# Another order of loads and first stages, probabilities turned by TensorE for some pairs, and five output halves kept for the end

## The chip, the cores and the metric

One Trainium2 chip, all 8 cores. Every core computes its own stretch of the sequence and they do not talk to each other. The metric is device time of the slowest core, in microseconds (us), as a median of several runs.

## The reference

One layer of an encoder on x (1, 16384, 1024), in float32. `h` is x under an RMS norm; `w_in` is 1024 x 2304.

```
proj = h @ w_in;  q, k, v, g_a, u_p, g_p = split(proj)      # 512, 128, 128, 512, 512, 512
a = banded_attention(q, k, v, rel_bias, attn_sink) * silu(g_a)
p = multiscale_pool(u_p, pool_w, pool_scale) * silu(g_p)
x = x + rmsnorm(concat([a, p]) @ w_out, post_norm_g)
```

The attention has 8 query heads of 64 and 2 key/value heads. Blocks of 128 queries see 384 keys (their own block, the one before, the one after; |i-j| <= 128), with a bias by bucketed distance and a learned sink logit in the softmax. The pooling takes centred means over 2, 4, 8 and 16 tokens in four groups of 128 channels, subtracts the token and maps each group by a 128 x 128 matrix.

## The kernel before

A core has 2048 tokens of its own and 128 more at each side: 18 tiles e of x, of 128 tokens each (0 to 17), and 16 output tiles t, which are also the query blocks b. Four segments s of 512 tokens group the projections. All names below are kinds of *tokens* (steps) in one list, `ORDER`, which `make_order` (L68) writes at build time by rules. Each of the five programs (`sp_program` L482, `pe_program` L551, `act_program` L682, `dve_program` L757, `pool_program` L851) walks the same list and issues its own part of each step; semaphores tie them. So a step's place in the list sets its place in every engine's queue, DMA issues of SyncE (SP) included, and an engine that waits for one step holds back all steps behind it.

The steps: `xq` squares an x tile on ScalarE, `xr` makes 1/rms on GpSimd, `xs` scales it (VectorE for the first ten tiles, L768), `xt` turns it by eight TensorE transposes (L577) and copies it to `hT` on VectorE (L775). `cast` converts a piece of W_in to bf16, half on ScalarE (L708), half on GpSimd (L872); `wout` does W_out on GpSimd (L890). `k`, `v`, `q`, `u`, `ga`, `gp` are projections of 512 tokens (8 matmuls of 512 columns, L587, L596, L608), copied out by ScalarE; a `gate` step on VectorE (L785) multiplies g by its sigmoid. `wa`, `yt`, `post`, `pp` are the pooling, on GpSimd, VectorE, TensorE and VectorE.

The attention goes by *pairs* (b, c), 64 of them: block b and the heads c and 4 + c. `qk` makes the scores of both heads (L632), VectorE adds bias and takes the maximum (L809, two instructions), ScalarE the exponential with its sum (L746, two). `pt` turns the 128 x 768 probabilities by one DMA transpose that SyncE issues (L533), and `pv` (L648), LAG = 4 rows of the schedule later, multiplies them with v into `ob`. After a block's four pairs, `on` normalizes (L816, L821), and `ot` turns the result (L656) and multiplies it with the gate (L828).

`oh` is one half (512 columns) of an output tile: 8 matmuls of 512 columns (L678), squared by ScalarE (L752); after both halves `sr` on GpSimd makes 1/rms (L882, L884), `of` on VectorE scales the halves into `os` (L847, two instructions), `rs` on GpSimd adds x (L977), and SyncE stores the tile (L509). `os` has two tiles, so `of` of tile t waits for the store of t - 2.

`make_order` starts with a fixed prologue up to the first scores, and then has one row per pair: `qk` of this pair, `pv` of an earlier one, `pt` of the last one, and one or two projection or output groups (`group()`), chosen from `todo` when `ready`. The groups are the filler between the pairs' steps. `k` 1 and `v` 1 stand in the prologue, behind which come the last casts of q's weights.

Loads: `LOADS` holds x tiles, pieces of W_in from the seventh on, W_out and residual tiles in the list's order, through a ring of NSLOT = 6 slots of 512 KB. SyncE issues load i + 6 when it reaches the step that gives back slot i. The first six pieces of W_in go to places of their own (`os`, and the space of W_out). The bias table B is read from a scratch in DRAM by two DMAs (`hk`).

## Time and profile before

| | |
|---|---|
| median of 3 runs | 328.75 us (328.09 to 328.85) |
| the profiled execution | 330.38 us |
| its span on the slowest core (core 3) | 329.3 us |
| spans of the eight cores | 320.3, 325.5, 326.0, 329.3, 326.0, 328.0, 325.8, 320.9 us |
| granted TensorE clock, means of the cores | 0.915 to 0.951 |
| busy: TensorE, ScalarE, VectorE, GpSimd | 80%, 53%, 52%, 46% of the span |
| DMA | 55.4 MB, mean 168 GB/s |

The span is the time from the first to the last instruction of a core. All rows below are from core 3. A matmul that reads 512 columns is one instruction; a row of the timeline merges neighbours of the same kind (x8) and gives, in brackets, how long the engine had been idle and what ended that. The granted clock is the share of 2.4 GHz that TensorE got in a stretch (1.00 or, at the lower of its two levels, 0.50).

### The profile page before, as it was taken

How to read it: one execution, taken by the hardware profiler on the slowest of the kernel's cores; microseconds unless marked ns; L12 is line 12 of the kernel's file. 1: busy time of each engine (PE TensorE's matmuls, PEld its weight loads, DVE VectorE, ACT ScalarE, POOL GpSimd, SP SyncE). 2: the span in 40 equal slices, each digit the busy share in tenths (PEclk: the TensorE clock that was granted, in tenths of full speed). 3: DMA queues.
4: the chain of work that ended last, by engine and by line, in shares of the span. 5: the costliest groups of instructions: out<-in, count | busy, mean ns of one | idle time of the engine just before them, and what ended most of it. 6: DMA issues, size and time to landing. Idle time of an engine off the chain costs nothing.

```text
span 329.3 us, 7154 instructions; the slowest of 8 cores (320.3 to 329.3 us)
## 1 busy us (share of the span) xinstructions
PE 264.9 (80%) x1874; PEld 134.4 (41%) x1874; DVE 171.2 (52%) x432; ACT 174.7 (53%) x453; POOL 151.5 (46%) x202
## 2 busy tenths in 40 slices
PE   0365594399998978998999989899997999994660
PEld 0134442135544432453667546564543444442220
DVE  0251105422557881768765666768674577963111
ACT  2524336437765652786666559476663556561110
POOL 1432323540389563675312667832164843337123
PEclk9999678559999995999999999999998899998777
DMA  6999923977699986299996646997919295944111
GB/s 153 306 316 291 245 107 82 315 219 152 137 238 233 282 196 150 43 211 218 234 174 81 166 82 159 187 293 101 190 22 184 48 201 125 119 121 151 66 64 64
DMA packets 67563, 55.38 MB, mean 168 GB/s; under 512 B 53274, under 2 KB 55836, under 8 KB 67524
## 3 DMA queue, kind: packets, MB, share of 16 engines
q1 hardware_dynamic: 67268, 54.83, 72.4%
q8 instruction: 17, 0.28, 0.4%
q14 instruction: 22, 0.18, 0.3%
q10 hardware_dynamic: 256, 0.09, 0.2%
HBM read 33.92 MB, written 8.40 MB: 129 GB/s over the span
## 4 chain that ended last, share of the span: by engine, by line
PE 53%; issue 11%; DMA 10%; POOL 10%; DVE 6%; ACT 6%; SPq 1%; DVEq 1%; POOLq 0%; ACTq 0%
PE ring L608 22%; PE ring L678 14%; DMA sb_slots<-x_ext 6%; PE sS L632 4%; DMA sb_PT<-sb_P 4%; PE ob L648 3%; PE ring L587 3%; PE ring L596 3%; POOL sb_os L977 3%; ACT sb_P L746 2%; DVE sb_os L847 2%; PE ring L577 2%; DVE sb_sc L809 2%; POOL sb_ta L945 1%; POOL sb_ta L953 1%
## 5 line engine op out<-in xcount | busy, mean ns | idle before, releaser
L608 PE MATMUL ring<-sb_hT,sb_Win_b 128*128 128x512 bf16 (+4 forms) x640 | 126.7, 349 | 7.0 <-DVE sb_hT L775 4.7
L746 ACT ACTIVATE sb_P<-sb_sc,sb_nm 128x385 bf16<-128x385 f32 x128 | 77.9, 609 | 63.8 <-DVE sb_nm L809 53.2
L809 DVE CUSTOM_DVE_ANT_0 sb_sc<-sS,sb_B 128x385 f32<-128x385 f32 x128 | 66.4, 555 | 41.0 <-PE sS L632 24.6
L608 PEld LDWEIGHTS ring<-sb_hT,sb_Win_b 128*128 128x128 bf16 x640 | 56.5, 100 | 56.4 <-issue 14.6
L678 PE MATMUL ring<-sb_Wout_b,sb_G 128*128 128x512 bf16 x256 | 66.3, 410 | 10.7 <-DVE sb_G L828 5.6
L977 POOL TENSOR_TENSOR sb_os<-sb_os,sb_slots 128x1024 f32<-128x1024 f32 x16 | 37.6, 2352 | 13.3 <-DVE sb_os L847 13.3
L678 PEld LDWEIGHTS ring<-sb_Wout_b,sb_G 128*128 128x128 bf16 x256 | 25.2, 104 | 41.6 <-issue 20.5
L847 DVE SCALAR_TENSOR_TENSOR sb_os<-ring,sb_rstd,sb_gpost 128x512 f32<-128x512 f32 x32 | 22.5, 745 | 24.7 <-POOL sb_rstd L884 20.9
L752 ACT ACTIVATE sb_junk<-ring 128x512 bf16<-128x512 f32 x32 | 18.8, 588 | 29.7 <-PE ring L678 29.7
L882 POOL TENSOR_SCALAR sb_r<-sb_ms 128x1 f32<-128x1 f32 x16 | 4.8, 300 | 58.6 <-ACT sb_junk L752 58.4
L945 POOL TENSOR_TENSOR sb_ta<-sb_upT 128x527 f32<-128x527 f32 x16 | 17.4, 1090 | 30.7 <-DVE sb_upT L790 13.4
L768 DVE TENSOR_SCALAR sb_xb<-sb_slots,sb_rstd 128x1024 bf16<-128x1024 f32 x10 | 8.9, 888 | 43.0 <-POOL sb_rstd L878 43.0
L632 PE MATMUL sS<-sb_kT,sb_qT 64*128 64x384 bf16 x128 | 25.8, 334 | 4.9 <-DVE sb_nm L809 4.0
L785 DVE SCALAR_TENSOR_TENSOR sb_G<-sb_tt,ring 128x512 bf16<-128x512 f32 x32 | 21.9, 684 | 14.2 <-ACT sb_tt L728 13.7
L876 POOL TENSOR_SCALAR sb_r<-sb_ms 128x1 f32<-128x1 f32 x18 | 4.5, 250 | 46.8 <-ACT sb_junk L696 46.5
L577 PE MATMUL ring<-sb_ident,sb_xb 128*128 128x128 bf16 x144 | 13.5, 249 | 15.3 <-DVE sb_xb L768 14.6
L648 PE MATMUL ob<-sb_v,sb_PT 128*128 128x64 bf16 x384 | 22.1, 194 | 2.7 <-DMA sb_PT<-sb_P 2.1
L746 ACT ACTIVATION_READ_ACCUMULATOR sb_P<-sb_sc,sb_nm 128x1 f32 x128 | 23.9, 187 | 0.0
L696 ACT ACTIVATE sb_junk<-sb_slots 128x1024 bf16<-128x1024 f32 x18 | 18.9, 1052 | 6.6 <-DMA sb_slots<-x_ext 6.2
L648 PEld LDWEIGHTS ob<-sb_v,sb_PT 128*128 128x128 bf16 x384 | 14.9, 98 | 13.4 <-issue 12.6
L728 ACT ACTIVATE sb_tt<-ring 128x512 f32<-128x512 f32 x32 | 18.5, 582 | 1.9 <-PE ring L608 1.9
L577 PEld LDWEIGHTS ring<-sb_ident,sb_xb 128*128 128x128 bf16 x144 | 10.9, 112 | 20.8 <-issue 19.5
(76 smaller groups left out, 281.7 us busy)
## 6 DMA issues: line engine op xcount, KB each, us to landing
sb_slots<-x_ext SPq DMA_DIRECT2D x34, 512.0 KB, 5.4
y<-sb_os SPq DMA_DIRECT2D x16, 512.0 KB, 5.2
sb_slots<-w_in SPq DMA_DIRECT2D x12, 512.0 KB, 7.3
sb_slots<-w_out SPq DMA_DIRECT2D x8, 512.0 KB, 5.0
sb_Wout_b<-w_in SPq DMA_DIRECT2D x4, 512.0 KB, 15.3
sb_B<-tab_scr SPq DMA_DIRECT2D x2, 768.0 KB, 17.7
sb_os<-w_in SPq DMA_DIRECT2D x2, 512.0 KB, 9.8
sb_PT<-sb_P SPq DMA_TRANSPOSE x64, 4.8
```

The lines of the kernel that those rows point to most:

```text
L577: m = pe.transpose(out=bank_b(tok)[:, dk, :], in_=xb[:, e % 2, dk * 128:(dk + 1) * 128], identity=ident[:])
L608: m = pe.matmul(bank(tok)[:, off:off + m_], lhsT=Win_b[:, dk, wcol:wcol + 128], rhs=hT[:, dk, col:col + m_], start=(dk == 0), stop=(dk == 7))
L632: m = pe.matmul(sS[:, g, 1 - g:385 - g], lhsT=qT[s % 2][64 * g:64 * g + 64, c, (b % 4) * 128:(b % 4 + 1) * 128], rhs=kT[64 * g:64 * g + 64 ...
L648: m = pe.matmul(ob[:, h * 64:(h + 1) * 64], lhsT=PT[:, (n - 1) % (LAG + 1), 3 * g + j, :], rhs=v[:, b + j, 64 * g:64 * g + 64], start=(j = ...
L678: m = pe.matmul(bank(tok), lhsT=lhs, rhs=Wout_b[:, ek, half * 512:(half + 1) * 512], start=(ek == 0), stop=(ek == 7))
L696: act.activation(out=junk[:], in_=slot(("xs", e)), func=AF.Square, scale=1.0 / 32.0, accum_out=ms[:, e:e + 1]).then_inc(sig["act_sq"], 1)
L746: act.activation(out=P[:, (n - 1) % 3, 31 + 385 * g:416 + 385 * g], in_=sc[:, g, :], func=AF.Exp, bias=nm[:, g:g + 1], scale=-1.0, accum_o ...
L785: dve.scalar_tensor_tensor(out=G[s % 2][:, c + (4 if which == "gp" else 0), :], in0=tt[:, (n - 1) % 2, :], scalar=1.0, in1=bank(tok[1:]), ...
L809: dve.tensor_tensor_reduce(out=sc[:, g, :], in0=sS[:, g, 0:385], in1=B[:, 4 * g + c, ::-1], scale=-1.0, scalar=3e38, op0=ALU.add, op1=ALU. ...
L847: dve.scalar_tensor_tensor(out=os_[:, t % 2, cols], in0=bank(("oh", t, half)), scalar=rstd2[:, t:t + 1], in1=gpost[:, cols], op0=ALU.mult, ...
L945: pool.tensor_tensor(out=ta[:, 1:L], in0=u[:, 0:L - 1], in1=u[:, 1:L], op=ALU.add).then_inc(sig["pool_win"], 1)
L977: pool.tensor_tensor(out=os_[:, t % 2, :], in0=os_[:, t % 2, :], in1=slot(tok), op=ALU.add).then_inc(sig["pool_res"], 1)
```

## The change

1. SyncE loads x tiles 0 to 3 ahead of any weight, then the two k/v pieces, tile 4, the four q pieces, tile 5 and at once table B. ScalarE's queue issues the small loads that the first scores need; the others are issued later.
2. The prologue is rewritten: casts 0 and 1 behind tile 3's square, all four casts of q directly behind v 0; k 1 and v 1 leave the prologue and come as the first groups after the first scores, as do tiles 6 and 7. In the first rows `CASTS` says how many pieces are cast.
3. Pairs 1 to 12 and the last 4 (`PE_TURNED`) are turned by six TensorE transposes into a ring bank and copied to `PT` by VectorE, in place of the DMA transpose; the others keep the DMA, as kind `dt`. `PV_STEP` moves the last `pv` steps forward.
4. Of each row the scores now stand ahead of the gates on VectorE.
5. Output halves are no longer taken while at most five groups are left, so five remain for the time after the last scores, where the steps of the last block are laid between them one by one.
6. For tiles 14 and 15 the residual is added by GpSimd in the first half and by VectorE in the second, and each half is stored by itself.

```diff
-    for e in range(6):
-        put(("xq", e), ("xr", e))
-        if e == 4:
-            put(("xt", 3), ("xs", 4), ("k", 0), ("v", 0))
-        else:
-            put(("xs", e))
-            if e:
-                put(("xt", e - 1))
-        if e < 2:
-            cast(1)
-        if e == 3:
-            put(("hk",))
-    cast(2)
-    put(("xt", 5), ("k", 1), ("v", 1))
-    cast(2)
-    put(("bias",))
-    put(("xq", 6), ("xr", 6), ("xs", 6), ("q", 0, 0), ("q", 0, 1), ("xq", 7), ("xr", 7), ("xs", 7), ("xt", 6), ("q", 0, 2), ("q", 0, 3))
-
-    pairs = [(b, c) for b in range(16) for c in range(4)]
-    todo = groups()
-    x_next, x_scale, x_turn = 8, [], [7]
+    def tile(e):
+        put(("xq", e), ("xr", e), ("xs", e))
+
+    tile(0)
+    tile(1)
+    put(("xt", 0))
+    tile(2)
+    put(("xt", 1), ("xq", 3), ("xr", 3))
+    cast(1)
+    put(("xs", 3), ("xt", 2))
+    cast(1)
+    put(("xt", 3), ("xq", 4), ("xr", 4), ("k", 0), ("xs", 4), ("v", 0), ("xt", 4))
+    cast(4)
+    put(("q", 0, 0), ("q", 0, 1))
+    tile(5)
+    put(("q", 0, 2), ("bias",), ("q", 0, 3), ("xt", 5))
+
+    pairs = ALL_PAIRS
+    todo = [("k", 1), ("v", 1)] + groups()
+    x_next, x_scale, x_turn = 6, [], []
...
         if kind == "oh":
-            return placed.get(("ot", s), mark) < mark and placed.get(("pp", s // 4, 3), mark) < mark
+            return placed.get(("ot", s), mark) < mark and placed.get(("pp", s // 4, 3), mark) < mark and (i >= len(pairs) or len(todo) > RESERVE + 2)
...
+    def finish(fresh):
+
+        put(*[("of", t) for t in fresh])
+        put(*[("rs", t) for t in norms])
+        norms[:] = fresh
+
     mark = 0
-    i = 0
-    while i < len(pairs) + LAG or todo or stores or norms or sums:
+    for i, pair in enumerate(pairs):
         mark = len(order)
         fresh, sums = sums, []
-        pair = pairs[i] if i < len(pairs) else None
+        while not (any(("k", k) in placed for k in range(5) if keys_end(k) >= pair[0] + 3) and ("q", pair[0] // 4, 3) in placed):
+            assert group()
+            work -= 1
+        put(("qk",) + pair)
         put(*soon)
         soon.clear()
-        if pair:
-            put(("qk",) + pair)
-        if LAG <= i < len(pairs) + LAG:
-            put(("pv",) + pairs[i - LAG])
-        if 1 <= i < len(pairs) + 1:
-            put(("pt",) + pairs[i - 1])
-        if LAG <= i < len(pairs) + LAG and pairs[i - LAG][1] == 3:
-            put(("on", pairs[i - LAG][0]))
+        for p in pairs:
+            if PV_STEP[p] == i:
+                put(("pv",) + p)
+                if p[1] == 3:
+                    put(("on", p[0]))
+                    blocks.append(p[0])
+        if i:
+            put(("pt" if pairs[i - 1] in PE_TURNED else "dt",) + pairs[i - 1])
...
         work += WORK
-        done = group() if work >= 1 else False
-        work -= done
+        if work >= 1:
+            work -= group()
-        if jobs:
-            cast(2 if i < 2 else 1)
+        cast(CASTS[min(i, len(CASTS) - 1)])
...
-        put(*[("of", t) for t in fresh])
-        norms.extend(fresh)
-        put(*[("rs", t) for t in stores])
-        stores = []
+        finish(fresh)
...
+    mark = len(order)
+    i = len(pairs)
+    assert not (adds or posts or pps or gates or soon), (todo, adds, posts, pps, gates, soon)
+
+    last = [[("pv",) + pairs[-2]], [("pt",) + pairs[-1]], [("pv",) + pairs[-1], ("on", 15)], [("ot", 15)]]
+    while todo or sums or norms:
+        mark = len(order)
+        fresh, sums = sums, []
+        if last:
+            put(*last.pop(0))
+        put(*[("sr", t) for t in fresh])
+        if len(todo) > 2 or not last:
+            group()
+        finish(fresh)
     return order
...
-WORK = 1.5
-LAG = 4
+WORK = 1.6
 APART = (18, 2, 2, 2)
 AHEAD = 10
+CASTS = (0, 1, 1, 2, 1)
+RESERVE = 3
+
+
+
+NPT = 5
+ALL_PAIRS = [(b, c) for b in range(16) for c in range(4)]
+PE_TURNED = ALL_PAIRS[:12] + ALL_PAIRS[-4:]
+PV_STEP = dict(zip(ALL_PAIRS, [i + 4 for i in range(56)] + [60, 60, 61, 62, 63, 63, 64, 64]))
...
+SHARED_RS = (14, 15)
...
         def store(t):
+            if t in SHARED_RS:
+                sp.wait_ge(sig["pool_res"], t + 1)
+                sp.dma_start(out=y_d[t * 128:(t + 1) * 128, 0:512], in_=os_[:, t % 2, 0:512]).then_inc(sig[f"os{t % 2}"], 16)
+                sp.wait_ge(sig["dve_res"], SHARED_RS.index(t) + 1)
+                sp.dma_start(out=y_d[t * 128:(t + 1) * 128, 512:1024], in_=os_[:, t % 2, 512:1024]).then_inc(sig[f"oh{t % 2}"], 16)
+                return
             sp.wait_ge(sig["pool_res"], t + 1)
             sp.dma_start(out=y_d[t * 128:(t + 1) * 128, :], in_=os_[:, t % 2, :]).then_inc(sig[f"os{t % 2}"], 16)
 
-        for i in range(NSLOT - 1):
+        for i in range(4):
             load(i)
-            if i < 2:
-                load_w_in(i, early[i], f"lw{i}")
+        for i in range(2):
+            load_w_in(i, early[i], f"lw{i}")
+        load(4)
         for i in range(2, EARLY):
             load_w_in(i, early[i], f"lw{i}")
-        load(NSLOT - 1)
-        sp.dma_start(out=sinkb[:], in_=bass.AP(sink_d.tensor, 0, [[0, 128], [1, 8]])).then_inc(sig["ld_small"], 16)
-        sp.dma_start(out=mrow1[:], in_=bass.AP(kmask_row_d.tensor, 0, [[0, 1], [EXT - 128, 2], [1, 128]])).then_inc(sig["ld_small"], 16)
-        sp.dma_start(out=mrow[:, 0, :], in_=bass.AP(kmask_row_d.tensor, 120, [[0, 128], [1, 24]])).then_inc(sig["ld_small"], 16)
-        sp.dma_start(out=mrow[:, 1, :], in_=bass.AP(kmask_row_d.tensor, 120 + 1536 + 504, [[0, 128], [1, 24]])).then_inc(sig["ld_small"], 16)
-        sp.dma_start(out=ps[:], in_=ps_d[:, :]).then_inc(sig["ld_small"], 16)
+        load(5)
+        sp.wait_ge(sig["scr"], 16)
+        sp.dma_start(out=B[:, 0:4, 0:384], in_=bass.AP(tab_scr.tensor, 0, [[1, 128], [512, 4], [1, 384]])).then_inc(sig["hank0"], 16)
+        sp.dma_start(out=B[:, 4:8, 1:385], in_=bass.AP(tab_scr.tensor, 4 * 512, [[1, 128], [512, 4], [1, 384]])).then_inc(sig["hank1"], 16)
...
-            if tok[0] == "hk":
-                sp.wait_ge(sig["scr"], 16)
-            if tok[0] == "pt":
-                n = NTH[tok]
+            if tok[0] == "dt":
+                n = PAIR_NO[tok[1:]]
                 sp.wait_ge(sig["act_exp"], 2 * n)
-                if n > LAG + 1:
-                    sp.wait_ge(sig["pe_group"], GROUP[("pv",) + PAIRS[n - LAG - 2]])
-                sp.dma_start_transpose(out=PT[:, (n - 1) % (LAG + 1), :, :], in_=P[:, (n - 1) % 3, 32:800]
-                                       ).then_inc(sig[f"sp_pT{(n - 1) % (LAG + 1)}"], 16)
+                if n > NPT:
+                    sp.wait_ge(sig["pe_group"], GROUP[("pv",) + ALL_PAIRS[n - NPT - 1]])
+                sp.dma_start_transpose(out=PT[:, (n - 1) % NPT, :, :], in_=P[:, (n - 1) % 3, 32:800]).then_inc(sig[TURNED[n][0]], 16)
...
+                    sp.dma_start(out=mrow[:, 0, :], in_=bass.AP(kmask_row_d.tensor, 120, [[0, 128], [1, 24]])).then_inc(sig["ld_small"], 16)
+                    sp.dma_start(out=mrow[:, 1, :], in_=bass.AP(kmask_row_d.tensor, 120 + 1536 + 504, [[0, 128], [1, 24]])).then_inc(sig["ld_small"], 16)
+                    sp.dma_start(out=ps[:], in_=ps_d[:, :]).then_inc(sig["ld_small"], 16)
...
+            elif kind == "pt":
+                n = PAIR_NO[tok[1:]]
+                pe.wait_ge(sig["act_exp"], 2 * n)
+                wait_bank(tok)
+                for j in range(6):
+                    m = pe.transpose(out=bank_b(tok)[:, j, :], in_=P[:, (n - 1) % 3, 32 + j * 128:160 + j * 128], identity=ident[:])
+                m.then_inc(sig["pe_group"], 1)
...
         act = nc.scalar
+        act.dma_start(out=gpre[:], in_=gpre_d[:, :]).then_inc(sig["ld_gpre"], 16)
         act.dma_start(out=relb[:], in_=relb_d[:, :]).then_inc(sig["ld_e"], 16)
         act.dma_start(out=ohs, in_=onehot_d[:, :]).then_inc(sig["ld_e"], 16)
-        act.dma_start(out=gpre[:], in_=gpre_d[:, :]).then_inc(sig["ld_gpre"], 16)
+        act.dma_start(out=sinkb[:], in_=bass.AP(sink_d.tensor, 0, [[0, 128], [1, 8]])).then_inc(sig["ld_sink"], 16)
+        act.dma_start(out=mrow1[:], in_=bass.AP(kmask_row_d.tensor, 0, [[0, 1], [EXT - 128, 2], [1, 128]])).then_inc(sig["ld_sink"], 16)
...
-                        act.wait_ge(sig[f"sp_pT{(n - 4) % (LAG + 1)}"], turned(n - 3))
+                        if ALL_PAIRS[n - 4] in PE_TURNED:
+                            act.wait_ge(sig["pe_group"], GROUP[("pt",) + ALL_PAIRS[n - 4]])
+                        else:
+                            act.wait_ge(sig[TURNED[n - 3][0]], TURNED[n - 3][1])
...
+            elif kind == "pt":
+                n = PAIR_NO[tok[1:]]
+                if n > NPT:
+                    dve.wait_ge(sig["pe_group"], GROUP[("pv",) + ALL_PAIRS[n - NPT - 1]])
+                dve.wait_ge(sig["pe_group"], GROUP[tok])
+                dve.tensor_copy(out=PT[:, (n - 1) % NPT, :, :], in_=bank_b(tok)[:, 0:6, :]).then_inc(sig["dve_pT"], 1)
+            elif kind == "rs" and tok[1] in SHARED_RS:
+                t = tok[1]
+                dve.wait_ge(sig["dve_out"], 2 * t + 2)
+                landed(dve, tok)
+                dve.tensor_tensor(out=os_[:, t % 2, 512:1024], in0=os_[:, t % 2, 512:1024], in1=slot(tok)[:, 512:1024], op=ALU.add).then_inc(sig["dve_res"], 1)
...
-                pool.wait_ge(sig["dve_out"], 2 * t + 2)
+                pool.wait_ge(sig["dve_out"], 2 * t + (1 if t in SHARED_RS else 2))
                 landed(pool, tok)
-                pool.tensor_tensor(out=os_[:, t % 2, :], in0=os_[:, t % 2, :], in1=slot(tok), op=ALU.add).then_inc(sig["pool_res"], 1)
+                n = 512 if t in SHARED_RS else 1024
+                pool.tensor_tensor(out=os_[:, t % 2, 0:n], in0=os_[:, t % 2, 0:n], in1=slot(tok)[:, 0:n], op=ALU.add).then_inc(sig["pool_res"], 1)
```

Two places show what the list does to the queues. The first is ScalarE's queue in the prologue, up to the first q copies. L696 squares an x tile, L713 and L718 copy k and v, L708 casts, L722 copies q. Before:

```order
L696 ACTIVATE sb_junk,sb_ms<-sb_slots 128x1024 x3
L713 CAST sb_kT<-ring 128x512
L718 CAST sb_v<-ring 128x512
L696 ACTIVATE sb_junk,sb_ms<-sb_slots 128x1024
L708 ACTIVATE sb_Win_b<-sb_Wout_b,sb_gpre 128x512 x2
L713 CAST sb_kT<-ring 128x256
L718 CAST sb_v<-ring 128x256
L708 ACTIVATE sb_Win_b<-sb_Wout_b,sb_gpre 128x512 x2
L696 ACTIVATE sb_junk,sb_ms<-sb_slots 128x1024
L722 ACTIVATE sb_qT<-ring 128x512 x2
```

and now, with L742 for the square, L754 for the cast, L759, L764 and L768 for k, v and q:

```order
L742 ACTIVATE sb_junk,sb_ms<-sb_slots 128x1024 x3
L754 ACTIVATE sb_Win_b<-sb_os,sb_gpre 128x256 x4
L742 ACTIVATE sb_junk,sb_ms<-sb_slots 128x1024
L759 CAST sb_kT<-ring 128x512
L764 CAST sb_v<-ring 128x512
L754 ACTIVATE sb_Win_b<-sb_Wout_b,sb_gpre 128x512 x4
L768 ACTIVATE sb_qT<-ring 128x512 x2
L742 ACTIVATE sb_junk,sb_ms<-sb_slots 128x1024
L768 ACTIVATE sb_qT<-ring 128x512 x2
```

All casts of q's four pieces have moved ahead of the second k and v; the casts of the first two pieces stand behind four squares.

The second is TensorE's queue from the scores of the last pair, (15,3), to its end. `ob<-sb_v` is a pv, `ring<-sb_ident,sb_onorm` turns a block's output, x16 with `sb_Wout_b` are two output halves. Before:

```order
L648 MATMUL ob<-sb_v,sb_PT 128x64 x6
L678 MATMUL ring<-sb_Wout_b,sb_G 128x512 x16
L648 MATMUL ob<-sb_v,sb_PT 128x64 x6
L656 MATMUL ring<-sb_ident,sb_onorm 128x128 x4
L648 MATMUL ob<-sb_v,sb_PT 128x64 x6
L678 MATMUL ring<-sb_Wout_b,sb_G 128x512 x16
L648 MATMUL ob<-sb_v,sb_PT 128x64 x12
L656 MATMUL ring<-sb_ident,sb_onorm 128x128 x4
L678 MATMUL ring<-sb_Wout_b,sb_G 128x512 x16
```

and now, where `ring<-sb_ident,sb_P` turns a pair's probabilities:

```order
L692 MATMUL ob<-sb_v,sb_PT 128x64 x12
L679 MATMUL ring<-sb_ident,sb_P 128x128 x6
L700 MATMUL ring<-sb_ident,sb_onorm 128x128 x4
L692 MATMUL ob<-sb_v,sb_PT 128x64 x6
L722 MATMUL ring<-sb_Wout_b,sb_G 128x512 x8
L679 MATMUL ring<-sb_ident,sb_P 128x128 x6
L722 MATMUL ring<-sb_Wout_b,sb_G 128x512 x8
L692 MATMUL ob<-sb_v,sb_PT 128x64 x6
L722 MATMUL ring<-sb_Wout_b,sb_G 128x512 x8
L700 MATMUL ring<-sb_ident,sb_onorm 128x128 x4
L722 MATMUL ring<-sb_Wout_b,sb_G 128x512 x16
```

Before, the two halves of one tile always stood together and the last four behind the waits of blocks 14 and 15; now single halves stand between the turns, pv steps and the block's own turn.

## Rows read from the trace of the kernel before

**Rows 1.** The page: the core's DMA traffic in 40 slices of the span, 8.2 us each.

```profile
GB/s 153 306 316 291 245 107 82 315 219 152 137 238 233 282 196 150 43 211 218 234 174 81 166 82 159 187 293 101 190 22 184 48 201 125 119 121 151 66 64 64
```

**Rows 2.** Stretches: their length, busy time of PE, PEld, DVE, ACT, POOL, granted clock, DMA share, GB/s.

```profile
64.00:122.00 58.00, 55.75 (x380) 25.54 (x380) 31.43 (x87) 34.81 (x86) 30.90 (x46) 0.93 0.95 216
122.00:286.00 164.00, 154.14 (x1178) 80.79 (x1178) 108.09 (x283) 101.28 (x280) 81.00 (x94) 0.97 0.74 150
...
294.00:329.00 35.00, 16.47 (x88) 7.10 (x87) 8.99 (x18) 5.79 (x18) 15.09 (x13) 0.80 0.22 81
```

**Rows 3.** Timeline of ScalarE, TensorE, 29 to 52 us: start, duration, instruction, [idle before it].

```profile
29.20 0.59 ACT L718 CAST sb_v<-ring 128x512 bf16<-128x512 f32 x1 [2.21 <-PE ring L596]
...
39.24 1.33 ACT L708 ACTIVATE sb_Win_b<-sb_Wout_b,sb_gpre 128x512 bf16<-128x512 f32 x2
...
41.04 5.30 PE L608 MATMUL ring<-sb_hT,sb_Win_b 128*128 128x512 bf16 x16 [2.16 <-ACT sb_Win_b L708]
...
51.18 0.32 PE L632 MATMUL sS<-sb_kT,sb_qT 64*128 64x384 bf16 x1 [0.94 <-ACT sb_qT L722]
```

**Rows 4.** Timeline from 54 to 69 us: the load of tile 9, its square, q 1,0.

```profile
54.54 0.34 SPq L497 DMA_DIRECT2D sb_slots<-x_ext  x1
...
60.00 1.06 ACT L696 ACTIVATE sb_junk<-sb_slots 128x1024 bf16<-128x1024 f32 x1 [1.52 <-DMA sb_slots<-x_ext]
...
64.32 3.57 PE L608 MATMUL ring<-sb_hT,sb_Win_b 128*128 128x512 bf16 x8 [4.68 <-DVE sb_hT L775]
```

**Rows 5.** Timeline of TensorE at the first output half.

```profile
125.07 3.15 PE L678 MATMUL ring<-sb_Wout_b,sb_G 128*128 128x512 bf16 x7 [3.58 <-POOL sb_Wout_b L890]
```

**Rows 6.** Timeline from 286 us to the end.

```profile
286.01 0.33 PE L632 MATMUL sS<-sb_kT,sb_qT 64*128 64x384 bf16 x1
...
301.25 1.41 DVE L847 SCALAR_TENSOR_TENSOR sb_os<-ring,sb_rstd,sb_gpost 128x512 f32<-128x512 f32 x2 [3.71 <-DMA y<-sb_os]
...
303.35 5.99 PE L678 MATMUL ring<-sb_Wout_b,sb_G 128*128 128x512 bf16 x16 [4.68 <-DVE sb_G L828]
...
314.16 0.38 PE L656 MATMUL ring<-sb_ident,sb_onorm 128*128 128x128 bf16 x4 [4.47 <-DVE sb_onorm L821]
...
315.44 5.08 PE L678 MATMUL ring<-sb_Wout_b,sb_G 128*128 128x512 bf16 x16 [0.89 <-DVE sb_G L828]
...
322.63 1.41 DVE L847 SCALAR_TENSOR_TENSOR sb_os<-ring,sb_rstd,sb_gpost 128x512 f32<-128x512 f32 x2 [7.56 <-POOL sb_rstd L884]
324.25 2.34 POOL L977 TENSOR_TENSOR sb_os<-sb_os,sb_slots 128x1024 f32<-128x1024 f32 x1 [1.72 <-DVE sb_os L847]
```

**Rows 7.** Chain of waits that ended last: one output half at full clock.

```profile
283.80 1.73 PE ring L678 x8
```

**Rows 8.** Timeline of pair (1,2): scores on TensorE, exponentials on ScalarE.

```profile
83.71 0.34 PE L632 MATMUL sS<-sb_kT,sb_qT 64*128 64x384 bf16 x2
...
85.75 0.60 ACT L746 ACTIVATE sb_P<-sb_sc,sb_nm 128x385 bf16<-128x385 f32 x1
```

**Rows 9.** Timeline: transposes of two x tiles on TensorE.

```profile
18.81 1.01 PE L577 MATMUL ring<-sb_ident,sb_xb 128*128 128x128 bf16 x8 [1.36 <-DVE sb_xb L768]
...
52.02 0.62 PE L577 MATMUL ring<-sb_ident,sb_xb 128*128 128x128 bf16 x8
```

**Rows 10.** Groups of instructions by line and shape: busy time, mean ns of one.

```profile
L809 DVE CUSTOM_DVE_ANT_0 sb_sc<-sS,sb_B 128x385 f32<-128x385 f32 x128 | 66.4, 555 | 41.0 <-PE sS L632 24.6 <-PE sS L635 7.7 <-ACT sb_P L746 7.3
...
L977 POOL TENSOR_TENSOR sb_os<-sb_os,sb_slots 128x1024 f32<-128x1024 f32 x16 | 37.6, 2352 | 13.3 <-DVE sb_os L847 13.3
...
L775 DVE COPY sb_hT<-ring 128x1024 bf16<-128x1024 bf16 x18 | 12.3, 683 | 5.8 <-PE ring L577 5.7
```

**Rows 11.** Timeline: VectorE scaling a tile alone, and beside a cast on GpSimd.

```profile
42.89 0.75 DVE L768 TENSOR_SCALAR sb_xb<-sb_slots,sb_rstd 128x1024 bf16<-128x1024 f32 x1 [7.64 <-POOL sb_rstd L878]
...
49.16 1.79 POOL L872 TENSOR_SCALAR sb_Win_b<-sb_slots,sb_gpre 128x512 bf16<-128x512 f32 x2
49.35 1.06 DVE L768 TENSOR_SCALAR sb_xb<-sb_slots,sb_rstd 128x1024 bf16<-128x1024 f32 x1 [5.71 <-POOL sb_rstd L878]
```

51 lines of the change are left out of this document (26 added, 25 removed).

## The prediction

> **What bounds the kernel now.** I read the busy time of whole stretches first, then three places of the timeline: where the core gets going, where it starts the output product, and where it ends. TensorE is the engine with most to do. From 64 to 286 us it is busy nearly all of the time, 56 of 58 and 154 of 164 us, while in the last 35 us it works only 16.5 [rows 2]. So the middle is bound by TensorE's own work, and whatever adds work there costs its full length; the two ends are chains of waits.
>
> The start: the first q group begins at 41.04 us, having waited 2.16 for ScalarE's cast of its weights. ScalarE had copied v 0 at 29.20 but cast the last q weights only at 39.24, since the copies of k 1 and v 1 stand between; the first scores come at 51.18 [rows 3]. The next q group (q 1,0) starts at 64.32, behind an x tile (9) whose load was issued at 54.54 and which was squared at 60.00 [rows 4]. So the slots of the load ring, given back by casts, set this stretch.
>
> The output product: its first group waited 3.58 us for GpSimd's cast of the last piece of W_out and began at 125.07, so TensorE had arrived at 121.5 [rows 5].
>
> The end: the first scores of pair (15,1) start at 286.01. Afterwards TensorE idles 4.68 us ahead of 303.35, behind a VectorE that itself stood 3.71 us for a store, and 4.47 us ahead of 314.16; two output halves take 5.99 us and, from 315.44, 5.08, for the most part at the half clock, and the last residual starts at 324.25 [rows 6]. At the full clock one half takes 1.73 us [rows 7].
>
> **The change, part by part.**
>
> *Start.* x0 to x3 now load ahead of every weight, and k 0 waits for x3 and casts 0 and 1. I take k 0 as 3 us earlier: x3 was the sixth big transfer and is the fourth, and one of 0.52 MB is about 1.7 us at the 300 GB/s of slices 2 to 4 [rows 1]; bounds 0 and 5. ScalarE then casts all q weights directly behind v 0's copy: that ends at 29.8, less 3, plus 4 pieces at 0.66 (1.33 for two) [rows 3], and q starts at 29.5 instead of 41.04. From q 0,0 to the first scores the work is nearly the same and took 10.1 us, so these come at 39.6 instead of 51.2: **11.6 us earlier**. Table B is issued behind six transfers fewer, so I do not let it wait.
>
> *From the first scores to q 1,0.* Most of that is given back, because more stands in this stretch than before. On ScalarE, counted from the first scores: exponentials of (0,0) to 2.6 [rows 8]; k 1's copy and tile 6's square to 4.1; exponentials (0,1), v 1, cast 6 to 6.9. Only cast 6 gives a slot to x8, which lands 5.4 us later [rows 4], at 12.3; x9's slot comes with cast 7 at 9.8. The square of x8, the exponentials (0,3) and casts 8 and 9 end at 15.8, then tile 9 is squared. From that square's start to q 1,0 it took 4.3 us [rows 4], because VectorE scales tile 9 ahead of copying tile 8, in both orders. That is 20.1; with waits of the issue I take 21, so q 1,0 comes at 60.6, **3.7 us earlier** than 64.3. Bounds: 11.6 earlier (nothing given back) and 3 later (a load comes late).
>
> *Turning by TensorE.* The first 12 pairs and the last 4 lose a DMA transpose and gain six 128x128 transposes on TensorE and one 128x768 copy on VectorE. Eight transposes took 0.62 us at the full clock [rows 9], six are 0.46. The copy is bounded by the 0.68 of the 1024 wide one and by its three quarters, 0.51 [rows 10]; I take 0.55. Four pairs turn before q 1,0, where TensorE idles anyway: free as long as loads set the pace there. Eight fall in the dense stretch: 8 x 0.46 = **3.7 us more**, fully paid. VectorE is busy 31 of 58 us there [rows 2], which covers its 8 x 0.55. Does TensorE stand in front of a transpose for its exponentials? They ended 2.6 us after the scores began [rows 8], while the transpose comes at the earliest after this pair's scores and pv, one group and the next pair's scores and pv, 0.8 + 1.7 + 0.8 = 3.3 us: no wait; bounds 0 and 1 us each. One pair fewer lies between q 1,0 and the output product (14, were 15): 1.0 less. TensorE arrives there at 60.6 + 57.2 + 3.7 - 1.0 = 120.5, instead of 121.5. GpSimd's list from u 1,0 to W_out's last cast is unchanged, and so is TensorE's up to the first output half, so I leave the 3.58 wait: 124.1 instead of 125.1, and one pair (0.6) further on. **Net of the first part: 1.6 us gained.**
>
> *Clock at the start.* Eight transposes at 18.81 took 1.01 us, and others at 52.02 took 0.62 [rows 9]: a stretch of little but transposes ran at half the clock, and q 1,0's group at 64.32 took 3.57 us, also at half [rows 4]. I leave that half clock as it was. The Trainium skill, "TensorE: Matmul & The Clock Gate", Part 4, states that transposes do not count as activity that raises the clock; the trace agrees, and by that rule the twelve early ones gain nothing on q 1,0's clock either.
>
> *Middle.* The same groups in nearly the same rows; on VectorE the scores now stand ahead of the gates. I take 0, bounds -2 and +2.
>
> *End.* Five output halves are held back and fill the gaps between the steps of block 15. At the start of (15,1) nine halves remained; now eight do, so this point comes 1.73 us later against the same work. From it I add up by the new order, with the durations of rows 6 to 10: scores, pv and transpose (15,0) to 1.9; half 12,0 waits for the last pooling product to 3.0, both halves of 12 to 6.5; scores (15,2), pv, transpose (15,1) to 8.1; 13,0 to 9.8; scores (15,3), two pv, transpose (15,2) to 11.5. VectorE is the late one here: it does tile 12's two halves (1.41) ahead of the scores (15,3) (2 x 0.56), then copies (15,2), at 13.0. So pv (15,2) waits 1.3; 13,1 to 14.9; transpose (15,3), 14,0 and pv (15,3) to 17.3; 14,1 to 19.0; the normalization, behind tile 13's 1.41, ends at 19.3; turn and gate product 0.5 each; 15,0 begins at 20.5 and 15,1 ends at 24.0. Square and rstd 2.1 (320.5 to 322.63 before), the split last residual 2.2, and 2.7 from the end of the last add to the end of the span (326.6 to 329.3) [rows 6]: 31.0 us. Before: 329.3 - 286.0 = 43.3. **Gain 43.3 - 1.7 - 31.0 = 10.6 us.** The waits in it are 1.3 us and shorter, so I keep the clock at full; bounds are a gain of 12.5 (no waits) and of 2.
>
> *Last residual.* It was two VectorE halves (1.41) [rows 6], a hop of 0.2 and one add of 2.35 on GpSimd [rows 10], 4.0 in all. Now GpSimd's half (1.18) starts behind the first half and VectorE's behind the second (0.75 at most): 2.2, which is 1.8 saved, already in the 10.6. Against that stands this: VectorE's scaling of a tile took 1.06 instead of 0.75 us when GpSimd cast beside it [rows 11], so the adds may hinder each other; I take 2.2, as 0.3 is small. The Trainium skill, "SBUF — State Buffer", Who interferes with whom, states that a VectorE operation with two SBUF inputs and a GpSimd operation that reads SBUF exclude each other for a whole instruction. By that rule the adds follow one another, 0.95 + 1.18 + 0.75 = 2.9, and the time is 0.7 us longer than the sum says.
>
> **Sum.** 1.6 + 10.6 = 12.2 us. The profiled execution took 330.4 us (span 329.3), so the changed one 318.2. The median of the runs shown, 328.75, is 1.6 lower: 316.6, taken as **316.5**.
>
> **The rivals.**
> *A, the start keeps its gain.* If x8 and x9 come early (no DMA transpose stands among the loads on SyncE in the first twelve pairs), q 1,0 comes up to 11.6 earlier and not 3.7: 316.5 - 7.9 = 308.6; half of it, 312.5. For it: a load is all that q 1,0 hung on [rows 4]. Against: slots are now given back one cast a pair.
> *B, the end at half clock.* The clock fell in the end before [rows 6]. If waits bring it down again, the five held halves take twice their 1.73 us: 316.5 + 8.7 = 325. Against: the waits are now 1.3 us, not 4.5.
> *C, slower than before.* The transpose on TensorE waits for exponentials, and these are queued on ScalarE behind squares that wait for x loads, as at 60.00 [rows 4]; each of the first 12 pairs then holds up TensorE with all groups behind it. It decides from 12.2 / 12 = 1.0 us a pair more than I counted, that is exponentials ending 4.3 us after their scores in all 12; at 1.4 us a pair the time is 316.5 + 17 = 333. Against: 2.6 in the dense stretch [rows 8].
>
> **How the numbers follow.** Forecast 60% (312 to 321), A 17%, B 16%, C 4%, and 3% for losses at both ends that cancel the gain. Together the bounds are: q 1,0 -8 or +7, transposes +8, middle 2, end -2 or +9. The range 309 to 323.5 leaves out the far parts of A and B and all of C, about 2 in 10. This measurement can tell 0.3%, 1.0 us, from no change. Faster 0.94 (forecast, A, B), same 0.02, slower 0.04.
>
> **What would show it.** First scores near 40 us and q 1,0 near 60; the output product from about 124 after a wait of some 3.5; from (15,1)'s scores to the end about 31 us, no idle time of TensorE over 2 us and its clock near 1.00 until the last half; two short last adds. I am wrong if the first scores come after 46, TensorE stands over 5 us in all for exponentials, or the end takes over 36 us.

## The result

The changed kernel takes **324.11 us** (median of 4 runs, 323.11 to 324.39), the kernel before took 328.8 on the same chip: ratio 0.984, 95% interval 0.9821 to 0.986, so 4.7 us faster, where 12.2 were predicted and the range ended at 323.5. In some executions the cores of one die run at a lower clock and take some per cent longer; the medians below count such executions, the ratios and their intervals leave them out. Its profiled execution took 323.96 us, with a span of 322.2 on core 0, the slowest; the other cores lie between 314.2 and 319.8.

The page of the changed kernel: the span, the busy times, the granted clock in 40 slices, the packets, two groups of TensorE and the group of exponentials.

```profile
span 322.2 us, 7359 instructions; the slowest of 8 cores (314.2 to 322.2 us)
...
PE 262.2 (81%) x1938; PEld 137.0 (43%) x1970; DVE 180.3 (56%) x450; ACT 176.0 (55%) x453; POOL 147.0 (46%) x202
...
PEclk9998796569999997799999999999999999997998
...
DMA packets 55050, 52.22 MB, mean 162 GB/s; under 512 B 40506, under 2 KB 43068, under 8 KB 55012
...
L645 PE MATMUL ring<-sb_hT,sb_Win_b 128*128 128x512 bf16 (+4 forms) x625 | 121.3, 343 | 13.6 <-DVE sb_hT L824 9.1
L795 ACT ACTIVATE sb_P<-sb_sc,sb_nm 128x385 bf16<-128x385 f32 x128 | 77.8, 609 | 53.4 <-DVE sb_nm L858 42.7
...
L722 PE MATMUL ring<-sb_Wout_b,sb_G 128*128 128x512 bf16 x244 | 61.2, 394 | 12.1 <-POOL sb_Wout_b L950 5.3
```

TensorE is again busy for 81% of the span. Two of its idle times stand out: 9.1 us at once for the copy of an x tile (L824), and 5.3 us for a cast of W_out (L950).

The stretches of [rows 2], with the last one from (15,1)'s scores to the end, on core 0 (columns as there):

```profile
64.00:122.00 58.00, 52.95 (x405) 26.83 (x414) 34.02 (x91) 35.27 (x86) 28.94 (x46) 0.94 0.58 167
122.00:286.00 164.00, 150.32 (x1154) 79.24 (x1173) 107.58 (x276) 100.39 (x274) 83.25 (x97) 0.98 0.67 150
288.30:322.20 33.90, 21.75 (x143) 10.42 (x144) 17.77 (x38) 10.63 (x32) 15.86 (x15) 0.92 0.24 94
```

From 122 to 286 us TensorE is nearly as busy as it was. The end is 33.9 us instead of 43.3, with TensorE at work for 21.8 of them; and DMA's share from 64 to 122 us fell from 0.95 to 0.58, since the DMA transposes are gone from it (with them put back, in the experiment with the first 12 pairs by DMA, it is 0.82 to 1.02 on the eight cores).

**The start, on core 3**, where ScalarE, SyncE and TensorE can be followed. The timeline from 46 to 65 us: issues of loads (SPq), squares of tiles 8 and 9 (ACT L742) and the first group of q 1,0 (PE L645).

```profile
46.20 0.34 SPq L529 DMA_DIRECT2D sb_slots<-x_ext  x1
46.59 1.73 SPq L576 DMA_DIRECT2D sb_mrow<-kmask_row  x1
48.37 0.43 SPq L577 DMA_DIRECT2D sb_mrow<-kmask_row  x1
48.84 0.43 SPq L578 DMA_DIRECT2D sb_ps<-pool_scale_pg  x1
49.31 0.43 SPq L579 DMA_DIRECT2D sb_ta<-pool_w  x1
49.84 0.45 SPq L520 DMA_DIRECT2D sb_slots<-w_in  x1
50.45 0.35 SPq L529 DMA_DIRECT2D sb_slots<-x_ext  x1
...
50.81 1.06 ACT L742 ACTIVATE sb_junk<-sb_slots 128x1024 bf16<-128x1024 f32 x1 [1.91 <-DMA sb_slots<-x_ext]
...
60.80 1.06 ACT L742 ACTIVATE sb_junk<-sb_slots 128x1024 bf16<-128x1024 f32 x1 [6.41 <-DMA sb_slots<-x_ext]
...
65.12 3.57 PE L645 MATMUL ring<-sb_hT,sb_Win_b 128*128 128x512 bf16 x8 [9.57 <-DVE sb_hT L824]
```

Read it from below. q 1,0 waited 9.57 us and came 4.3 after the square of tile 9; that square waited 6.41 us for its load; the load was issued at 50.45 and so took 10.3 us, against 5.4 before [rows 4]. Ahead of it on SyncE stand four small loads. Three of them (two rows of the mask, the scale) the change moved here from the program's start. The fourth, the pool weights, stood behind the same cast before, but there that cast released tile 9's load, and the pool weights came behind it; now the same cast releases tile 8's, and they come ahead of tile 9's. Before, on core 3, with tile 9's load at 54.54:

```profile
54.93 0.43 SPq L544 DMA_DIRECT2D sb_ta<-pool_w  x1
```

And this is what the 16 DMA engines did in that time (same columns as [rows 2]):

```profile
46.00:50.00 4.00, 2.58 (x22) 1.75 (x23) 3.37 (x9) 2.91 (x8) 1.48 (x3) 0.78 0.71 127
50.00:54.00 4.00, 2.62 (x21) 1.53 (x18) 2.21 (x7) 3.19 (x8) 1.74 (x4) 0.50 0.16 29
54.00:58.00 4.00, 1.22 (x10) 0.78 (x8) 2.30 (x7) 0.38 (x1) 0.83 (x1) 0.50 0.91 268
58.00:62.00 4.00, 0.00 (x0) 0.00 (x0) 0.00 (x0) 1.21 (x3) 0.00 (x0) 0.50 0.97 359
```

By 50.5 us the four small loads, a piece of W_in and tile 9 had been issued, and yet from 50 to 54 us only 29 GB/s moved, with the DMA engines busy for 0.16 of the time. The large ones came through afterwards, tile 9 together with pieces of W_in.

**The output product**, on core 0: the same wait as in [rows 5], 5.31 us where it was 3.58, and eight matmuls at half the clock.

```profile
128.85 3.55 PE L722 MATMUL ring<-sb_Wout_b,sb_G 128*128 128x512 bf16 x8 [5.31 <-POOL sb_Wout_b L950]
```

**The end**, on core 0: TensorE's waits over 0.8 us from 284 us on and two scores between them, and what VectorE did from 289 to 292.

```profile
284.97 1.89 PE L722 MATMUL ring<-sb_Wout_b,sb_G 128*128 128x512 bf16 x7 [1.69 <-DVE sb_os L907]
...
288.31 0.33 PE L669 MATMUL sS<-sb_kT,sb_qT 64*128 64x384 bf16 x1
...
291.98 3.78 PE L722 MATMUL ring<-sb_Wout_b,sb_G 128*128 128x512 bf16 x10 [1.73 <-DVE sb_G L896]
...
297.21 0.33 PE L669 MATMUL sS<-sb_kT,sb_qT 64*128 64x384 bf16 x1
...
303.29 0.33 PE L692 MATMUL ob<-sb_v,sb_PT 128*128 128x64 bf16 x6 [0.96 <-DVE sb_PT L865]
...
310.18 0.38 PE L700 MATMUL ring<-sb_ident,sb_onorm 128*128 128x128 bf16 x4 [0.86 <-DVE sb_onorm L881]
311.45 3.61 PE L722 MATMUL ring<-sb_Wout_b,sb_G 128*128 128x512 bf16 x15 [0.89 <-DVE sb_G L888]
```

```profile
289.33 1.41 DVE L907 SCALAR_TENSOR_TENSOR sb_os<-ring,sb_rstd,sb_gpost 128x512 f32<-128x512 f32 x2 [0.85 <-POOL sb_rstd L944]
290.65 0.41 DVE L888 TENSOR_TENSOR sb_G<-ring,sb_G 128x512 bf16<-128x512 bf16 x1
290.98 0.74 DVE L896 SCALAR_TENSOR_TENSOR sb_G<-ring,sb_ps,sb_G 128x512 bf16<-128x512 f32 x1
```

(15,1)'s scores are at 288.31. The output product of tile 12 waits until 291.98 for the last pooling product (L896), which VectorE does only behind the two output copies of tile 11 (L907, 1.41 us), which themselves stood 0.85 for GpSimd. Of the sixteen matmuls that follow (one record is missing), the first three run at full clock, then some eight at half, 0.43 us from one to the next instead of 0.22. This fall to half came on cores 0, 3, 5 and 7; on the other four the same group ran at full clock behind the same wait. The waits of 4.68 and 4.47 us of [rows 6] are gone, and the last two halves run at full clock.

### The profile page after: what moved, and what is told of

It reads as the page before. It is cut to its first block, busy times and chain, and to the rows that moved or that the text cites. A ratio compares the mean times of both kernels' runs of the same rounds, so it can differ in the third digit from the quotient of the medians.

```text
span 322.2 us, 7359 instructions; the slowest of 8 cores (314.2 to 322.2 us)
## 1 busy us (share of the span) xinstructions
PE 262.2 (81%) x1938; PEld 137.0 (43%) x1970; DVE 180.3 (56%) x450; ACT 176.0 (55%) x453; POOL 147.0 (46%) x202
## 3 DMA queue, kind: packets, MB, share of 16 engines
q1 hardware_dynamic: 54608, 51.68, 61.6%
## 4 chain that ended last, share of the span: by engine, by line
PE 59%; issue 10%; POOL 8%; DMA 7%; DVE 6%; ACT 5%; SPq 1%; ACTq 1%; DVEq 0%; POOLq 0%
PE ring L645 26%; PE ring L722 13%; PE sS L669 4%; PE ob L692 4%; DMA sb_slots<-x_ext 3%; PE ring L624 3%; PE ring L633 3%; DMA sb_upT<-onehot 2%; DMA sb_PT<-sb_P 2%; POOL sb_rstd L938 2%; ACT sb_P L795 2%; POOL sb_os L1039 1%; POOL sb_xb L955 1%; PE ring L614 1%; PE ring L679 1%
## 5 line engine op out<-in xcount | busy, mean ns | idle before, releaser
L645 PE MATMUL ring<-sb_hT,sb_Win_b 128*128 128x512 bf16 (+4 forms) x625 | 121.3, 343 | 13.6 <-DVE sb_hT L824 9.1
L795 ACT ACTIVATE sb_P<-sb_sc,sb_nm 128x385 bf16<-128x385 f32 x128 | 77.8, 609 | 53.4 <-DVE sb_nm L858 42.7
L645 PEld LDWEIGHTS ring<-sb_hT,sb_Win_b 128*128 128x128 bf16 x640 | 56.6, 99 | 60.9 <-issue 18.2
L722 PE MATMUL ring<-sb_Wout_b,sb_G 128*128 128x512 bf16 x244 | 61.2, 394 | 12.1 <-POOL sb_Wout_b L950 5.3
L1039 POOL TENSOR_TENSOR sb_os<-sb_os,sb_slots 128x1024 f32<-128x1024 f32 (+1 forms) x16 | 35.5, 2221 | 15.3 <-DVE sb_os L907 15.3
L722 PEld LDWEIGHTS ring<-sb_Wout_b,sb_G 128*128 128x128 bf16 x256 | 24.3, 101 | 38.3 <-issue 15.7
L817 DVE TENSOR_SCALAR sb_xb<-sb_slots,sb_rstd 128x1024 bf16<-128x1024 f32 x10 | 9.2, 924 | 35.6 <-POOL sb_rstd L938 34.5
L907 DVE SCALAR_TENSOR_TENSOR sb_os<-ring,sb_rstd,sb_gpost 128x512 f32<-128x512 f32 x32 | 22.5, 745 | 10.0 <-POOL sb_rstd L944 9.9
L669 PE MATMUL sS<-sb_kT,sb_qT 64*128 64x384 bf16 x128 | 25.2, 337 | 0.4 <-DVE sb_nm L858 0.2
L742 ACT ACTIVATE sb_junk<-sb_slots 128x1024 bf16<-128x1024 f32 x18 | 18.9, 1052 | 10.0 <-DMA sb_slots<-x_ext 9.1
L774 ACT ACTIVATE sb_tt<-ring 128x512 f32<-128x512 f32 x32 | 18.5, 588 | 8.3 <-PE ring L645 8.3
L768 ACT ACTIVATE sb_qT<-ring 128x512 bf16<-128x512 f32 x16 | 9.5, 594 | 16.5 <-PE ring L645 16.4
```

Source lines behind the costliest of these rows:

```text
L645: m = pe.matmul(bank(tok)[:, off:off + m_], lhsT=Win_b[:, dk, wcol:wcol + 128], rhs=hT[:, dk, col:col + m_], start=(dk == 0), stop=(dk == 7))
L669: m = pe.matmul(sS[:, g, 1 - g:385 - g], lhsT=qT[s % 2][64 * g:64 * g + 64, c, (b % 4) * 128:(b % 4 + 1) * 128], rhs=kT[64 * g:64 * g + 64 ...
L722: m = pe.matmul(bank(tok), lhsT=lhs, rhs=Wout_b[:, ek, half * 512:(half + 1) * 512], start=(ek == 0), stop=(ek == 7))
L742: act.activation(out=junk[:], in_=slot(("xs", e)), func=AF.Square, scale=1.0 / 32.0, accum_out=ms[:, e:e + 1]).then_inc(sig["act_sq"], 1)
L774: act.activation(out=tt[:, (n - 1) % 2, :], in_=bank(tok), func=AF.Tanh, scale=0.5).then_inc(sig["act_tanh"], 1)
L795: act.activation(out=P[:, (n - 1) % 3, 31 + 385 * g:416 + 385 * g], in_=sc[:, g, :], func=AF.Exp, bias=nm[:, g:g + 1], scale=-1.0, accum_o ...
```

## The experiments

All are made from the changed kernel. They ran in three sets, in which the kernel before took 329.11 (small loads early, tile turned first, output half behind W_out, first 12 pairs by DMA), 329.95 (mask rows alone, pooling product first on top of the early loads, residual unshared, three edits together) and 329.74 us (the rest); the first set ran on another chip than the others, so across sets the ratios are compared. The table, which the sections below refer to, gives the median, the ratio to the kernel before with its 95% interval, and, from the eight cores of the profiled execution, the range over the cores of: q 1,0's start; from there to the first output half; from there to the scores (15,1); and from those to the core's end.

```
                             us      ratio (95%)             q 1,0        to out. half  to (15,1)    to the end
before                       328.8   1                       59.3 - 64.3  58.0 - 61.1   159.3-161.1  42.1 - 44.1
changed                      324.11  0.984  (.9821-.986)     60.1 - 67.3  61.6 - 62.4   158.8-159.5  32.2 - 34.6
small loads early (a)        318.66  0.9692 (.9671-.9713)    56.3 - 61.5  61.2 - 63.0   158.8-160.9  32.2 - 34.5
mask rows alone early        320.59  0.9727 (.9679-.9774)    57.0 - 63.9  61.4 - 62.8   158.9-159.7  32.2 - 34.1
tile turned first (b)        321.15  0.9746 (.9717-.9775)    53.1 - 58.7  62.3 - 68.7   158.8-160.1  33.9 - 35.2
output half behind W_out (c) 324.02  0.9837 (.979-.9884)     60.4 - 67.8  62.4 - 63.3   154.1-156.3  32.2 - 35.3
first 12 pairs by DMA (e)    324.16  0.9816 (.9759-.9873)    60.8 - 67.3  59.2 - 59.9   159.0-161.6  32.5 - 36.3
pooling product first (d)    322.58  0.9763 (.9718-.9808)    59.8 - 69.1  61.2 - 62.8   158.1-159.2  30.3 - 30.4
(a) + pooling product first  313.91  0.9516 (.947-.9561)     56.4 - 59.5  61.5 - 62.9   158.1-160.1  30.3 - 30.5
(a) + residual unshared      320.69  0.974  (.9702-.9777)    56.7 - 61.6  61.6 - 62.8   158.8-160.8  34.5 - 36.4
(a) + last 4 pairs by DMA    319.76  0.9687 (.9659-.9715)    55.8 - 60.8  61.5 - 62.8   159.0-159.7  33.5 - 37.6
(a) + b, c                   313.49  0.9505 (.9452-.9558)    54.0 - 59.3  62.3 - 63.4   152.5-155.7  32.2 - 35.1
(a) + b, c, d                308.86  0.9369 (.935-.9389)     53.4 - 59.1  62.2 - 63.6   153.6-155.5  30.3 - 30.5
(a) + b, c, d, e             307.64  0.9337 (.9299-.9375)    55.3 - 59.5  59.5 - 60.9   151.9-156.7  30.7 - 33.1
```

**Small loads early.** The four loads are issued right behind those of table B, and no longer behind the cast that gives x9 its slot.

```diff
         sp.dma_start(out=B[:, 4:8, 1:385], ...).then_inc(sig["hank1"], 16)
+        sp.dma_start(out=mrow[:, 0, :], ...).then_inc(sig["ld_small"], 16)
+        sp.dma_start(out=mrow[:, 1, :], ...).then_inc(sig["ld_small"], 16)
+        sp.dma_start(out=ps[:], in_=ps_d[:, :]).then_inc(sig["ld_small"], 16)
+        sp.dma_start(out=poolw_f, ...).then_inc(sig["ld_late"], 16)
```

> The changed kernel with its four small loads (two mask rows, the pooling scale, the pooling matrices) issued right behind table B at the start, not behind x8. Changed kernel: q 1,0 at 60 to 67 us on the eight cores, x9's square waits 6.4 us for its load, which takes 10 us from its issue. Theory S (the small loads hold up the DMA engines ahead of x9): x9 lands within 6 us, q 1,0 comes 4 to 5 us earlier on every core and the time falls by 3 to 4 us, to 320.5. Theory L (x9 is late because cast 7 gives its slot back late and because it shares the bandwidth with W_in's pieces): q 1,0 moves by less than 1.5 us, time 323 to 325. Theory P (GpSimd's chain to W_out's last cast sets the pace whatever the start does): q 1,0 earlier but the wait ahead of the first output half grows by the same, time 323 to 325.

It took 318.66, 5.4 us less. Core 3 again, the same stretches and the issues and the square of tile 8:

```profile
46.00:50.00 4.00, 2.48 (x21) 1.29 (x20) 3.36 (x10) 3.36 (x8) 1.70 (x4) 0.90 0.98 325
50.00:54.00 4.00, 2.70 (x21) 1.73 (x21) 3.38 (x8) 3.97 (x11) 2.95 (x5) 0.50 0.72 231
```

```profile
45.07 0.34 SPq L529 DMA_DIRECT2D sb_slots<-x_ext  x1
...
47.92 0.34 SPq L529 DMA_DIRECT2D sb_slots<-x_ext  x1
...
48.43 1.06 ACT L741 ACTIVATE sb_junk<-sb_slots 128x1024 bf16<-128x1024 f32 x1 [0.64 <-DMA sb_slots<-x_ext]
...
51.95 1.04 ACT L741 ACTIVATE sb_junk<-sb_slots 128x1024 bf16<-128x1024 f32 x1
```

Tile 9's load, issued at 47.92, is there by 51.95 at the latest: 4.0 us at most, not 10.3, and the DMA engines moved 231 GB/s where they had moved 29. The small loads were the cause. A smaller part of it is SyncE's own time for issuing them: tile 9's load was issued 4.25 us behind tile 8's in the changed kernel and is issued 2.85 behind it here. From the first scores to q 1,0 the eight cores took 20.7 to 26.6 us (median 24.9) in the changed kernel and 17.4 to 19.5 (18.8) now.

**Mask rows alone early.** The same, with ps and the pool weights left where they were.

> The changed kernel, with only the two broadcast loads of the mask row (128 x 24 numbers each) issued right behind table B; the scale ps and the pool weights stay where they were, ahead of tile 9's load. Theory (the two loads of 128 short rows are what delays tile 9 behind them: they took 5.9 us from issue to landing): nearly all of the 5.4 us that moving all four gave, so 318.5 to 319.5 us, q 1,0 at 57 to 62. Rival 1 (any small load ahead of tile 9 delays it, or SyncE's own issue time does): about half, 321 to 322. Rival 2 (the pool weights, 128 x 4 x 128 numbers, are the slow one): 323.5 to 324.5, q 1,0 at 60 to 67 as before.

320.59: most of the gain, though the intervals of the two ratios overlap. The traces show the shares more clearly: from the first scores to q 1,0 the cores took 18.5 to 22.3 us (median 20.3), so of the 6.1 us between 24.9 and 18.8 the two mask rows took 4.6 and the other two loads 1.5. That is one execution of each kernel; the scale and the pool weights were not moved one by one. In this run cores 0, 5 and 6 also began their first scores later (41.5 to 43.0) than the rest (38.0 to 38.9).

**Tile turned first.** In the first six rows the transpose of a tile (and so VectorE's copy of it) is listed ahead of the scaling of the next.

```diff
+        early_turn = i < 6
+        if early_turn:
+            put(*[("xt", e) for e in turning])
         put(*[("xs", e) for e in x_turn])
```

> The changed kernel with the turning of a tile listed ahead of the scaling of the next one in the first rows, so that VectorE copies tile 8 before it waits for tile 9. If q 1,0 stands only behind the order on VectorE (head of line), it starts at 56 to 58 us instead of 60 to 67, and the half-clock part of it shrinks; since ScalarE still squares tile 9 ahead of the next exponentials, TensorE then waits for those, and the time falls by 1 to 3 us. If tile 9 is what everything needs anyway (its exponentials and the next scores), q 1,0 moves but the time stays within 1 us of 324.1.

321.15, 3 us less. q 1,0 reads tiles up to 8 and not 9; it waited for tile 9's load only because VectorE had tile 9's scaling ahead of tile 8's copy. With that undone it comes some 9 us earlier (53.1 to 58.7, median 54.7, where it was 63.8). But on core 5, where it came at 53.7, more than 6 us are given back before the output product (68.7 from there to the output half, where the changed kernel has at most 62.4). TensorE's next long wait there, and ScalarE's:

```profile
63.26 0.80 PE L682 MATMUL ring<-sb_ident,sb_P 128*128 128x128 bf16 x6 [5.13 <-ACT sb_P L798]
```

```profile
60.66 1.06 ACT L745 ACTIVATE sb_junk<-sb_slots 128x1024 bf16<-128x1024 f32 x1 [9.33 <-DMA sb_slots<-x_ext]
```

The exponentials stand behind tile 9's square, and TensorE's transpose stands behind the exponentials. This is the mechanism of rival C; it happened here at one pair, not at twelve. Five other cores stood 1.6 to 2.1 us at that place, two not at all; what else lengthened their way to the output half (up to 67.2) was not followed.

**Output half behind W_out.** The first output half may be listed only once the last cast of W_out is.

```diff
         if kind == "oh":
-            return placed.get(("ot", s), mark) < mark and ...
+            return placed.get(("wout", 7), mark) < mark and placed.get(("ot", s), mark) < mark and ...
```

> The changed kernel, in which the first output half is listed only behind W_out's last cast, with gate groups in its place. Changed kernel: 5.3 us of waiting for GpSimd ahead of it, then 2 us lost at the half clock. If that wait is TensorE's own loss: it falls under 1 us, the first output half starts later in the list, and the time falls by 4 to 6 us, to 319. If GpSimd's pooling chain behind it is the real bound (it idles 5.2 us for VectorE's pooling product before), the wait moves to other groups and the time falls by less than 2 us.

The wait and the half clock are gone (no wait of TensorE over 0.5 us from 112 us to the first half, and 1.89 us for its eight matmuls), yet the time is the same within the interval. From q 1,0 to (15,1) the cores took 216.8 to 218.8 us, some 3.4 less than the changed kernel's 220.3 to 221.8. A new wait took back a part, TensorE 3.35 us for VectorE's output copy ahead of the turn of an x tile at 143.50 on core 0; and the latest core of that run (4) had q 1,0 at 67.6 and an end of 35.2.

**First 12 pairs by DMA.**

```diff
-PE_TURNED = ALL_PAIRS[:12] + ALL_PAIRS[-4:]
+PE_TURNED = ALL_PAIRS[-4:]
```

> The changed kernel with the first 12 pairs turned by DMA again; only the last 4 by TensorE. By my sum the twelve cost 3.7 us in the dense stretch (8 x 0.46) and nothing before q 1,0: then the stretch from q 1,0 to the first output half is 3 to 4 us shorter (61.6 to 58). Against that the DMA transposes stand among the loads on SyncE, which waits for the exponentials: if that matters, x9 comes later and q 1,0 with it. Sum of both: 321 to 324 if the price of TensorE's turning is the larger; over 325 if keeping SyncE free is what the twelve are for.

324.16, no difference. The first scores and q 1,0 are where they were, so the DMA transposes that the change took away had not been in the way of the loads. From q 1,0 to the output half it is 2.5 us shorter (median 59.4, where it was 61.9): this is what turning eight pairs on TensorE in the dense stretch cost. Some 1.0 us of it is given back up to (15,1) and 1.2 in the end (means of the eight cores), so the time doesn't show it. The wait for W_out stays (5.31 to 5.42).

**Pooling product first.** VectorE does the last pooling products ahead of an output tile's copies; alone, and with the small loads early.

```diff
             put(adds.pop(0))
+        if pps and pps[0][1] == 3:
+            put(pps.pop(0))
         finish(fresh)
```

> The changed kernel with nothing but the last pooling products ahead of the copies of an output tile. Theory (the end's lateness and the start's are independent): (15,1) to the end 30.4 us in place of 32.2 to 34.5 on every core, and 324.1 becomes 320.5 to 322, less the more the slowest core was one with 33.9. Rival (the 4.7 us that this edit gave on top of early small loads came mostly from starts that happened to be early in that run): 322.5 to 323.5.

> The kernel with the four small loads early, and besides VectorE does the four last pooling products ahead of the copies of an output tile (it stood behind tile 11's copies of 1.41 us, and TensorE idled 1.73 us for it at 292 in the changed kernel and then ran ten matmuls at the half clock). Theory (that idle and the half clock behind it both come from this order): (15,1) to the end 33.9 becomes about 30.5 to 31.5 us, time 315.5 to 316.5. Rival (the half clock there has another cause, the idle of 1.69 us ahead of (15,1)'s scores): only the idle goes, 1.0 to 1.7 us, 317 to 318; or tile 11's copies come late in turn and the end is no shorter, 318 to 319.

From (15,1) to the end it is 30.3 to 30.5 us on all sixteen cores of the two runs, where it was 32.2 to 34.6. TensorE and VectorE of core 4 in the first of them:

```profile
291.85 0.49 PE L681 MATMUL ring<-sb_ident,sb_P 128*128 128x128 bf16 x6 [0.28 <-ACT sb_P L797]
292.19 3.61 PE L724 MATMUL ring<-sb_Wout_b,sb_G 128*128 128x512 bf16 x15
295.73 0.33 PE L671 MATMUL sS<-sb_kT,sb_qT 64*128 64x384 bf16 x1
```

```profile
290.50 0.75 DVE L898 SCALAR_TENSOR_TENSOR sb_G<-ring,sb_ps,sb_G 128x512 bf16<-128x512 f32 x1
291.16 1.41 DVE L909 SCALAR_TENSOR_TENSOR sb_os<-ring,sb_rstd,sb_gpost 128x512 f32<-128x512 f32 x2
```

No wait ahead of tile 12's halves, and both in 3.6 us. The edit also shortens TensorE's wait ahead of the output half before (15,1), from 1.69 to 1.03 us, so the runs do not tell which of the two waits brought the half clock. Alone the edit gave 1.5 us by the medians and 2.5 by the ratios: the end did what the theory said and the time came out in the rival's range, since that run's starts went up to 69.1. On top of the early loads it gave 4.7 by the medians and 5.8 by the ratios, of which 3.0 is the end (mean of the cores).

**Residual unshared.** `SHARED_RS = ()`, on top of the early loads.

> The kernel with the four small loads early, and besides the last two tiles' residual is added by GpSimd alone, as before the change. Theory (sharing saves the difference between 2.35 us on GpSimd alone and VectorE's 1.19 for its half, started at the same moment): 1.0 to 1.3 us slower than 318.7, 319.7 to 320.0. Rival 1 (my term of the prediction, 1.8 us): 320.5. Rival 2 (the adds hinder each other and the split saves nothing): 318.4 to 319.0.

320.69, 2.0 us more than the early loads alone by the medians, 1.6 by the ratios, whose intervals just overlap. The end of core 0, first here, then in the changed kernel (copies of the last tile's two halves, then the adds):

```profile
311.65 1.41 DVE L906 SCALAR_TENSOR_TENSOR sb_os<-ring,sb_rstd,sb_gpost 128x512 f32<-128x512 f32 x2 [3.75 <-POOL sb_rstd L943]
...
313.26 2.34 POOL L1038 TENSOR_TENSOR sb_os<-sb_os,sb_slots 128x1024 f32<-128x1024 f32 x1 [1.72 <-DVE sb_os L906]
```

```profile
317.18 1.41 DVE L907 SCALAR_TENSOR_TENSOR sb_os<-ring,sb_rstd,sb_gpost 128x512 f32<-128x512 f32 x2 [1.77 <-POOL sb_rstd L944]
...
318.14 1.26 POOL L1039 TENSOR_TENSOR sb_os<-sb_os,sb_slots 128x512 f32<-128x512 f32 x1 [1.06 <-DVE sb_os L907]
...
318.76 1.18 DVE L870 TENSOR_TENSOR sb_os<-sb_os,sb_slots 128x512 f32<-128x512 f32 x1 [0.17 <-DVE sb_os L907]
```

From the start of the copies to the end of the adds: 3.95 unshared, 2.76 shared. Over the whole end it is 2.2 us in the mean of the cores: 34.5 to 36.4 against 32.2 to 34.5.

**Last 4 pairs by DMA.** `PE_TURNED = ALL_PAIRS[:12]`, on top of the early loads.

> The kernel with the small loads early, and besides the last four pairs turned by DMA as before the change. Theory (a DMA turn takes some 2 us more than TensorE's with VectorE's copy, and block 15 is a chain of such turns, partly filled by output halves): (15,1) to the end 35 to 38 us in place of 32.3 to 34.5, time 320.5 to 322. Rival (the held output halves fill the wait and VectorE, now without four copies of 0.55 us, is earlier): 317 to 318.5.

The end is 2.5 us longer in the mean of the cores (33.5 to 37.6), but the time, 319.76, cannot be told from the 318.66 of the early loads (ratios 0.9687 and 0.9692). On three cores the end is not longer than 34.3.

**All together.** The early loads with the tile turned first and the output half behind W_out; then also with the pooling product first; then also with the first 12 pairs by DMA.

> Three edits together: the four small loads early, a tile turned ahead of the scaling of the next in the first six rows, and the first output half only behind the last cast of W_out. Theory (the start hangs on tile 9's way through load, square, scaling and turn, and both first edits shorten that way; the output product's wait of 3.5 us grows when TensorE arrives earlier, and the third edit puts other work there): q 1,0 at 53 to 57, no idle over 1 us ahead of the first output half, time 313 to 315.5. Rival 1 (the first edit alone takes the whole of it, the scaling then no longer stands in the way): 316 to 318. Rival 2 (GpSimd's casts of W_out set the pace of what follows, whatever the start does): 318 to 319, as the first edit alone.

> Four edits together: small loads early, a tile turned ahead of the scaling of the next in the first six rows, the first output half behind the last cast of W_out, and the last pooling products ahead of the copies of an output tile. Theory (three places that do not touch each other: start, W_out, end): the end is again 30.4 us, against 32.2 to 35.1 in the kernel with the first three, the rest as there: 309.5 to 311. Rival (the end is late because groups moved behind the W_out wait now end later and VectorE has its backlog there, so the order of one pooling product decides less): 312.5 to 313.5.

> The four edits, and the first 12 pairs turned by DMA as before the change. Theory (the transposes on TensorE cost 0.3 us each of the eight that stand in the dense stretch, 2.3 us in all, and nothing waits for the DMA in their place): 2.3 us less than the kernel with the four edits, 307 to 309. Rival 1 (DMA transposes among the loads of the start delay x8 and x9): q 1,0 one to three us later, and no change or up to 1 us slower, 310 to 312. Rival 2 (what is saved is given back in a later wait, as in the single edit, which took 324.16): 309.5 to 311.

313.49, 308.86 and 307.64. With four edits the time is 15 us below the changed kernel and 21 below the one before, more than the 10 to 11 us to which their single gains add up: a gain at one place shows fully only once the cores are no longer late at another. The fifth makes the stretch behind q 1,0 2.5 us shorter again, but the stretch ahead of it 1.5 us longer (first scores to q 1,0, median 17.4 where it was 15.8), and its 1.2 us in the time lie within the intervals. With four edits TensorE works 56.76 of the 58 us from 64 to 122 on core 6, and the first output half starts without a wait, at full clock:

```profile
121.28 1.89 PE L726 MATMUL ring<-sb_Wout_b,sb_G 128*128 128x512 bf16 x8
```

## Why the prediction was wrong

It said 12.2 us and 4.7 came. The step that failed is q 1,0 at 60.6: the load of tile 9 was taken to be there when ScalarE came to it, and behind four small loads it landed 6.4 us later than that on core 3. The end was taken too short as well. None of the three named signs of being wrong appeared: the first scores came before 46, TensorE stood 3.0 us in all for exponentials, and no end took over 36. In spans, 317.1 was foretold (329.3 less 12.2) and 322.2 measured, 5.1 more. On core 0 this is: q 1,0 later by 6.7 (67.3, not 60.6); from there to the output half 1.9 shorter (61.6, not 63.5); from there to (15,1) 2.5 shorter (159.5, not 162.0); the end 2.9 longer (33.9, not 31.0). Sum 5.2. The miss would be 9.6 without the two stretches that came out shorter. Most of what they gave is not explained, so it is luck that the number came this near.

- **First scores, 39.6.** Seven cores had 38.3 to 39.9, core 0 42.0. Right on seven: the order of loads and casts gave what it was said to give. The 2.4 us of core 0 are part of its 6.7 above; what made them is not known (its first q group began at 31.14, core 1's at 29.41).
- **q 1,0 at 60.6: the step that failed.** 21 us behind the first scores were foretold, and 25.3 measured on core 0, 25.2 on core 3. "x9's slot comes with cast 7 at 9.8" was right (its cast ended 9.0 us behind the first scores on core 3), and so were the 4.3 us from tile 9's square to q 1,0. Wrong was to let x9's load be there when ScalarE came to it: I counted which cast frees its slot and not what SyncE issues ahead of it, though the diff moves three loads exactly there, beside a fourth that already stood there. The issue came 1.5 us behind the cast and the landing 10.3 behind the issue, where 4.0 are enough without them. The edit that moves the four alone gives 5.4 us, and then this stretch takes 17.4 to 19.5, less than the 21 foretold. The bounds did hold "3 later (a load comes late)", and 67.3 is 3.0 later than before, so this alone reaches the edge of what was allowed for.
- **Turning by TensorE, 8 x 0.46 = 3.7.** Fully paid, as said, but smaller: 2.5 measured by undoing it. I took the duration of the eight transposes (0.62) times six eighths; the next instruction starts before that duration is over. In the changed kernel's end six transposes hold TensorE for 0.34 from start to start, and 8 x 0.34 is 2.7. The four ahead of q 1,0 were free while a load held q 1,0, as said.
- **W_out's wait, 3.58 kept.** It is 5.31. That GpSimd's list is unchanged says nothing of when TensorE arrives. It arrived 56.3 us behind q 1,0 on core 0 (128.85 less 5.31 less 67.28), where I had 59.9: 1.2 of the 3.6 is the turning that costs less, the other 2.4 I can't account for. About half of the 3.6 came back as the longer wait (1.7).
- **Clock at the start, half at q 1,0.** As said: q 1,0's group took 3.57 us on core 3 as before. TensorE had stood for 9.57 us ahead of it, so this does not test the rule on transposes. Nor was that wait needed for it: with the tile turned first the wait is 1.05 us on most cores and the group takes 3.57 all the same.
- **Middle, 0.** 2.5 us better, beyond my bound of 2. ScalarE waits for VectorE's scores 42.7 us in all, where it waited 53.2, which fits scores that stand ahead of gates in VectorE's list; no run tested it.
- **The end, 31.0.** The part from (15,2)'s scores on was nearly right: 24.5 foretold, 25.0 measured (322.2 less 297.21), and 0.5 of that is the residual. Wrong was the part ahead of it, 6.5 foretold and 8.9 measured: I let half 12,0 wait until 3.0, and it began at 3.7 and then ran at half clock (5.3 us for two halves, 3.6 at full). I had not carried on VectorE's list the wait of 0.85 ahead of tile 11's copies, and held that a wait this short leaves the clock alone. With the pooling product ahead of those copies, 12,0 begins 1.8 behind (15,1), and the end is 30.3 to 30.5 on every core. So rival B came true at one group on four of the eight cores, for 1.7 us, and not for five halves.
- **Last residual, 1.8 saved.** Measured 2.3 over the whole end on core 0 (from the start of the last tile's two output halves to the end 13.0 unshared, 10.75 shared). Of that 1.2 is the adds; 0.6 is GpSimd, which is no longer busy with tile 14 when tile 15's sum is ready (4.6 us from the output half to its next step, unshared 5.2); 0.5 lies behind the adds, where the last store has half the bytes (2.3 to the end, unshared 2.7). The adds themselves took 2.76 from the copies' start, where I had 2.2: GpSimd's add ends at 319.40, VectorE's only at 319.94, 1.18 after its start, 0.54 after GpSimd's. The other pair of adds, for tile 14, shows the same (1.19). This fits their having excluded each other; no run has VectorE's add without GpSimd's beside it. The Trainium skill, "SBUF — State Buffer", Who interferes with whom, states just this for a VectorE operation with two inputs in SBUF beside a GpSimd one that reads it; the trace agrees in so far as the two adds took 2.76 together, and the 2.9 that followed from the rule was the nearer figure.
- **Rival A** rested on the missing DMA transposes; bringing them back in the changed kernel moved neither the first scores nor q 1,0, so there they decided nothing; with four other edits in place it made q 1,0 1.5 us later, so they count once nothing else holds it. q 1,0 did have some 8 us in it (63.8 in the changed kernel, 55.9 with four edits, medians), 5 of them beyond the forecast, but by another way, as tiles and loads were ordered.
- **Rival C**: with the tile turned first, TensorE stood 5.13 us for exponentials on one core, and up to 2.1 on five others at the same place. In the changed kernel such waits add up to 3.0 us on core 0, nearly all ahead of q 1,0, which waited for its load anyway.

What stays open: how the small loads held up the large ones; what the scale and the pool weights cost one by one; why core 0 had its first scores 2.4 us later; and what made TensorE's way from q 1,0 to (15,1) some 4.9 us shorter than I counted (2.4 ahead of the output half, 2.5 behind it). Part of the last may be the choice of core: before, the stretch from q 1,0 to the output half took 58.0 to 61.1 on the eight cores, and I started from the 60.7 of core 3.

## What to carry to other kernels

A load that is moved must be followed on the queue of its issuer: write down what stands behind it there and who needs that next. Four small loads ahead of an x tile, three of them moved there from the program's start, took back 5.4 us, more than the 4.7 that the change had left. When a stretch ends in a wait, look for an operand that the waiting group does not read: q 1,0 hung on tile 9 and the output half on another tile's copies only because VectorE's list had them in that order. And the time is that of the latest of eight cores, so an edit that makes the end 2 to 4 us shorter shows as 1.5 to 2.5 us while the starts still scatter over 9.

## What the runs showed of the hardware

**Small loads hold back large ones.** A load of 128 rows of 24 numbers (12 KB) took 5.9 us from issue to landing on core 3 (median of the two), and for 4 us the core moved 29 GB/s with large loads already issued behind it. On other cores the dip was shorter (core 1 moved 255 GB/s from 50 to 52 us, core 3 21), which fits the scatter of the cores' starts (first scores to q 1,0: 20.7 us on core 1, 25.2 on core 3). The Trainium skill, "DMA: Bandwidth & Descriptors", Why small descriptors are slow (HBM only), puts a fixed cost on every short piece that a DMA engine moves. Such a cost would show as busy engines, and in the 4 us of the dip they were busy for 0.16 of the time; so the dip is mostly a time in which they stood. What kept the large loads back is not shown.

**The clock after a wait of 1.7 us.** The same group of 16 matmuls behind the same wait ran at half the clock on some cores and at full on others, and the wait before that (1.69 us, 7 us earlier) was the same too; cores 1 and 5 of the kernel with early loads:

```profile
281.93 5.30 PE L721 MATMUL ring<-sb_Wout_b,sb_G 128*128 128x512 bf16 x16 [1.73 <-DVE sb_G L895]
```

```profile
283.21 3.61 PE L721 MATMUL ring<-sb_Wout_b,sb_G 128*128 128x512 bf16 x16 [1.72 <-DVE sb_G L895]
```

This is why the end has two lengths, 32.3 and 33.9 us. In the two runs of the pooling product first, where that wait is gone and the one before it is 1.0 us, no core fell to half there.

**A wait that doesn't move with the start.** TensorE's wait for W_out's last cast was 3.58 to 3.59 us on all cores before and 5.31 to 5.48 on all cores with the new order, whether q 1,0 came at 53 or at 67 us and whether the first pairs were turned by TensorE or by DMA. It looks as if both sides of that wait hang on one event further up, which no run tested; what did take it away was other work in its place.
